# Hybrid encoder block on eight cores: two gate projections of the last part issued ahead of quarter 3's inverse transform, its PSUM banks reordered, two weight slabs loaded behind the parked results

## The edit

`gate_p(0)` and `gate_p(1)` are issued in quarter 3 between `pool_out` and `inverse(3)`. For them to write banks 1 and 3, the inverse of quarter 3 takes its banks in the order 0, 2, 4, 5, 6, 7, 1, 3, and its waits on bank readers move with them: s = 2 to 5 wait for the Silu reads and s = 6 and 7 for the first two Sigmoids. `gate_p(0)` now waits for the last level-1 adds and copies of the forward transform (`l1s` 32, `kx_s` 16) in place of `i_yh` 32 and `p_yp` 32, and of course still for slab 0. The gates 2 to 5 wait for the inverse groups that used their banks. ScalarE does its first two Sigmoids after `f_s` 48, and the wait for `i_y` 32 stands before the third. The buffers `tms` and `tmt` are laid out so that the first two Sigmoids don't write over `itab(3)`. On GpSimd's queue slab 2, and with it slab 3 behind it, is issued only when both loads of `yp` have landed. All else is as before.

```diff
+        def ybank(q, s):
+            return bank((0, 2, 4, 5, 6, 7, 1, 3)[s] if q == 3 else s)
...
         def tms(n):
-            return arf(A_FT + (n % 4) * 1024, 512)
+            return arf(A_FT + ((n % 4 + 4) % 6) * 1024, 512)
 
         def tmt(n):
-            return arf(A_FT + 4096 + (n % 2) * 1024, 512)
+            return arf(A_FT + 2048 + (n % 2) * 1024, 512)
...
-                        if s >= 4:
+                        if q < 3 and s >= 4:
 
                             e.wait_ge(p_sz, 8 * q + (8, 5, 6, 7)[s - 4])
+                        elif q == 3 and 2 <= s < 6:
+                            e.wait_ge(p_sz, 24 + (8, 5, 6, 7)[s - 2])
+                        elif q == 3 and s >= 6:
+                            e.wait_ge(g_sg, s - 5)
...
-                        group(bank(s), pairs).then_inc(i_y, 1)
+                        group(ybank(q, s), pairs).then_inc(i_y, 1)
...
+            def gate_p(n):
+                half, dcl, tb = n // 16, n // 4 % 4, n % 4
+                if n % 16 == 0:
+                    e.wait_ge(ld_ws[2 * half], 16)
+                if n == 0:
+                    e.wait_ge(l1s, 32)
+                    e.wait_ge(kx_s, 16)
+                if n in (2, 3):
+                    e.wait_ge(i_yh, 24 + 2 * n)
+                if n in (4, 5):
+                    e.wait_ge(i_yh, 27 + n)
+                if n >= 4:
+                    e.wait_ge(g_sg, n - 3)
+                group(bank(2 * (n % 4) + 1), [(ws3(2 * half)[:, dcl, j, :], hTr[:, j, tb])
+                                              for j in range(8)]).then_inc(g_g, 1)
...
                 if q < 3:
                     u_proj(q + 1, 0, 0, range(2))
+                else:
+                    gate_p(0)
+                    gate_p(1)
                 inverse(q)
...
-            for n in range(4):
+            for n in range(2, 4):
                 gate_p(n)
...
-            e.wait_ge(i_y, 32)
             for n in range(32):
+                if n == 0:
+                    e.wait_ge(f_s, 48)
+                if n == 2:
+                    e.wait_ge(i_y, 32)
                 e.wait_ge(g_g, n + 1)
...
-                    e.tensor_tensor(out=yhq[:, cc, ts], in0=bank(s), in1=gg(cc)[:, ts], op=ALU.mult).then_inc(i_yh, 1)
+                    e.tensor_tensor(out=yhq[:, cc, ts], in0=ybank(q, s), in1=gg(cc)[:, ts], op=ALU.mult).then_inc(i_yh, 1)
...
                 elif i < 4:
                     e.wait_ge(ly, 64)
+                    if i == 2:
+                        e.wait_ge(ld_yp, 32)
```

## The computation

```python
h = rms_norm(x, g_norm)
proj = h @ w_in + b_in          # hy_in (3 x 1024), hy_z, pl_in, pl_z, and two gates of 1024
gates = sigmoid(proj[..., o4:].reshape(B, L, 2, D))
x0, x1, v = split(centred_short_conv(hy_in, conv_w, conv_b))
y_h = bidir_long_conv(v * x1, k_fwd, k_bwd, hyena_d) * x0 * silu(hy_z)
y_p = multiscale_pool_mixer(pl_in, pool_w, pool_b, pool_scale) * silu(pl_z)
merged = gates[..., 0, :] * (y_h @ w_hyena_out) + gates[..., 1, :] * (y_p @ w_pool_out)
out = rms_norm(x + merged @ w_out, g_final)
```

## The kernel as it stood

| | |
|---|---|
| time, median of 3 runs | 987.44 us (986.91 to 988.02) |
| profiled execution, its own time | 989.65 us |
| its span on the slowest core | 988.1 us (all cores 984.5 to 988.1) |
| TensorE matmul busy on that core | 936.5 us, 95% |
| VectorE, ScalarE, GpSimd busy | 674.6, 428.8, 68.8 us |

### Its profile

One profiled execution on the slowest core, in us unless ns is written; L12 is line 12 of the kernel. 1 busy time (PEld: TensorE's weight loads), 2 busy tenths in 40 slices (PEclk: granted clock), 3 DMA queues, 4 the chain that ended last, 5 costly groups with the idle time before them and its releaser, 6 DMA issues.

```text
span 988.1 us, 15754 instructions; the slowest of 8 cores (984.5 to 988.1 us)
## 1 busy us (share of the span) xinstructions
PE 936.5 (95%) x5628; PEld 540.7 (55%) x5628; DVE 674.6 (68%) x827; ACT 428.8 (43%) x645; POOL 68.8 (7%) x107
## 2 busy tenths in 40 slices
PE   4399999999999999999999999998999999999996
PEld 1364687544578744468754457873444444444442
DVE  3868699978779997869997877999222121122476
ACT  4967534427733535853442774252112212111243
POOL 1000000000000000000000000001000002333200
PEclk9689999999999999999999999999999999999999
DMA  9942210673311186221067212118972235041297
GB/s 276 214 106 40 67 43 23 192 156 88 50 64 44 56 208 158 42 66 44 22 191 157 90 28 65 43 51 224 229 200 43 43 49 122 1 66 20 71 283 244
DMA packets 34624, 103.28 MB, mean 105 GB/s; under 512 B 3246, under 2 KB 6062, under 8 KB 32499
## 3 DMA queue, kind: packets, MB, share of 16 engines
q1 hardware_dynamic: 21651, 78.67, 25.9%
q0 software_dynamic: 12896, 23.60, 16.4%
HBM read 109.06 MB, written 15.73 MB: 126 GB/s over the span
## 4 chain that ended last, share of the span: by engine, by line
PE 82%; DVE 6%; issue 5%; ACT 3%; DMA 2%; DVEq 0%; ACTq 0%; SPq 0%
PE ps L491 79%; DMA out<-s_PW 2%; DVE s_AR L1328 1%; ACT s_AR L997 1%; PE ps L503 1%; DVE s_AR L1318 1%; PE ps L581 1%; DMA s_PW<-zT 1%; PE ps L716 1%; PE ps L515 1%; DVE s_AR L1344 1%; ACT s_AR L884 0%; DVE s_AR L1473 0%; PE ps L722 0%; ACT s_AR L899 0%
## 5 line engine op out<-in xcount | busy, mean ns | idle before, releaser
L491 PE MATMUL ps<-s_AR 128*128 128x256 bf16 (+1 forms) x2304 | 349.2, 309 | 3.4 <-DVE s_AR L1473 2.5
L491 PEld LDWEIGHTS ps<-s_AR 128*128 128x128 bf16 x2304 | 225.1, 98 | 115.7 <-issue 8.0
L491 PE MATMUL ps<-s_HT,s_AR 128*128 128x512 bf16 (+1 forms) x1056 | 233.9, 374 | 1.1 <-DVE s_AR L1522 1.1
L491 PE MATMUL ps<-s_HT,s_PW 128*128 128x512 bf16 x768 | 170.3, 379 | 0.0
L491 PEld LDWEIGHTS ps<-s_HT,s_AR 128*128 128x128 bf16 x1056 | 103.7, 98 | 119.9 <-issue 2.0
L491 PEld LDWEIGHTS ps<-s_HT,s_PW 128*128 128x128 bf16 x768 | 75.0, 98 | 85.4
L1328 DVE SCALAR_TENSOR_TENSOR s_AR<-s_AR,s_par 128x1536 f32<-128x1536 f32 x80 | 99.1, 1281 | 24.9 <-ACT s_AR L1028 13.7
L1530 DVE TENSOR_TENSOR s_AR<-ps,s_AR 128x512 bf16<-128x512 f32 x32 | 22.1, 692 | 89.6 <-PE ps L491 89.6
L1537 DVE TENSOR_TENSOR s_AR<-ps,s_AR 128x512 f32<-128x512 f32 x32 | 22.1, 691 | 88.4 <-PE ps L491 88.4
L1172 ACT ACTIVATE s_AR<-ps,s_par 128x512 f32<-128x512 f32 x32 | 22.0, 688 | 88.6 <-DVE s_AR L1537 78.2
L491 PE MATMUL ps<-s_PW,s_AR 128*128 128x512 bf16 x256 | 59.8, 379 | 0.0
(11 more groups left out here) (126 smaller groups left out, 1018.6 us busy)
## 6 DMA issues: line engine op xcount, KB each, us to landing
s_AR<-ftab SPq DMA_DIRECT2D x32, 512.0 KB, 3.4
s_AR<-itab SPq DMA_DIRECT2D x16, 1024.0 KB, 8.9
s_AR<-x_tiles SPq DMA_DIRECT2D x16, 512.0 KB, 13.7
s_PW<-x SPq DMA_DIRECT2D x16, 512.0 KB, 7.9
out<-s_PW SPq DMA_DIRECT2D x15, 512.0 KB, 6.9
s_PW<-w_in POOLq DMA_DIRECT2D x12, 512.0 KB, 9.7
s_AR<-w_in POOLq DMA_DIRECT2D x8, 512.0 KB, 15.5
yhs<-s_AR SPq DMA_DIRECT2D x4, 1024.0 KB, 6.4
```

The source lines that it names most:

```text
L491: last = e.matmul(out, lhsT=l, rhs=r, start=(start and i == 0), stop=(stop and i == len(pairs) - 1))
```

## Measured

Run time stayed within half a per cent, down by 0.21%.

The changed kernel took 985.99 us (median of 21 runs) against 987.87 us for the kernel before in the same sessions (its three first runs had given 987.44). The ratio is 0.9979, with a 95% interval of 0.9972 to 0.9986: faster by 2.1 us, where 2.5 had been forecast. One execution in some of either kernel is disturbed and much longer; ratios leave these out.

A forecast was written before the change was run, and what follows sets the result against it. TensorE, busy 95% of the span, was taken as the bound. Slowest core 1 gains 2.16 us, plus 0.34 for the clock, so 2.5: 987.44 - 2.5 = 984.9 us, range 982.9 to 987.1.

The forecast's parts named there:

- The waits removed: TensorE's waits ahead of quarter 3's inverse, 2.48 us, and behind it, 1.05 us, were both to go.
- the sum: Per-core gains: at most 5.38, 3.69, 3.78 us on cores 0, 1, 5; with slab 0's wait 5.0, 2.2, 1.8.
- The new wait: TensorE at the two moved gates waits for slab 0: 0.34, 1.53 and 2.03 us on cores 0, 1 and 5.
- the share of 358 GB/s: At this rate per core, tables and slab 0 need 17.6 us and land at 682.3; the trace's 284 GB/s was preferred.
- The forecast case: Late cores wait for slab 0 ahead of the gates, clock stays full: 983.9 to 985.9 us, chance 0.46.
- a rival with 0.18: Clock falls behind slab 0's wait on core 5 or 1: only 0.5 to 1.4 us won, 986.0 to 986.9; chance 0.18.
- T: Distance from the old gate_p(0) to the span's end: 285.77, 285.18 and 283.38 us on cores 0, 1 and 5.
- P: End of quarter 3's last pool_out group: 683.13, 685.41 and 685.82 us on cores 0, 1 and 5.
- The output part giving it back: Rival: cores meet again in the output part and wait for stores; 0.7 us won, 986.8 us, chance 0.12.
- The argument from distances: Cores 0 and 1, 0.6 us apart at gate_p(0), become 3.47 apart, one output tile (3.45), so may meet again.
- The bound of 0.83 us: Largest wait of out_p(0) for the pool results on core 0 without holding slab 2 back; no wait was forecast.
- Costs put at nothing: Moved Silus, Sigmoids, the 1.28 us table load, VectorE's backlog and later slabs 2 and 3 were to cost nothing.

The follow-up runs named there:

- The experiments that bring the slab in time: Changed kernel with slab 0's first quarter loaded separately, 0.9946; with two tables issued behind slab 0, 0.9951; with the quarter and last table behind slab 0, 0.9942.
- the two versions without the hold: Changed kernel with slabs 2 and 3 issued right behind slab 1, ratio 0.9988; the same with slab 0's first quarter as its own load, 0.9985.
- the last experiment: Changed kernel with slab 0's first quarter as its own load and the last inverse table issued behind all of slab 0: ratio 0.9942, 982.35 us.

## Review

### Why the prediction was right, and where it wasn't

**The waits removed.** As forecast: both are gone on all cores, and the distance without losses, 290.1 us, is 3.9 below the 293.94 and 294.02 of before on cores whose clock was kept, against the 3.69 and 3.78 of the sum.

**The new wait.** It came where and on whom it was put, and somewhat longer: forecast 0.3 on leading and 1.5 to 2 on late cores, measured 0 to 0.53 and 1.73 to 2.66, on core 1 2.13 where the sum had 1.53. Going by the landing in the trace was right, and not by the share of 358 GB/s that the Trainium skill states (HBM Reference, Specifications (TRN2)). The experiments that bring the slab in time show that nothing else bound these cores.

**The step that failed** is the clock behind this wait. The forecast case has it at the full level; in the profile it fell on two of the four late cores, for 1.69 us each, and those two set the time. I had this as a rival with 0.18. Count every idle time that the profiles show at the gates and at `out_p(0)`, in the changed kernel and the two versions without the hold: behind those of 1.91 to 3.02 us the clock fell in 7 of 15 cases, behind the 12 of up to 1.73 us in none. If four late cores wait some 2 us and each keeps its clock with a chance of 8 in 15, all four do in 8% of the executions; that is an estimate, and takes the cores as independent. The rival should have had the larger chance.

**What made up for it.** The end of the span was mis-sized too. The sum carried T as it was, with 285.18 us on core 1. In the profile after, core 1 has 8.75 - 6.67 = 2.08 us less from the last matmul to the end, and no core waits for a store. So for core 1 the sum lacked 1.69 us of clock and 0.60 of wait and had 2.08 too much at the end, which nearly cancelled; P was 1.64 earlier, and 985.94 became 984.5. That the forecast of the time came so close is in part luck. Against the median, 2.1 us where 2.5 was said, the clock's share is a likely reason; how much of it is that, and how much the chance of where late cores stand, isn't settled.

**The output part giving it back**: it didn't. The argument from distances doesn't hold. The pairs end 3.5 to 6.2 us apart after the change and VectorE shows no store waits; the waits are 7.5 us in sum on cores 0 and 1 before, 0.6 us apart, and 6.7 and 4.9 on cores 2 and 3 of the last experiment, also 0.65 us apart. In all ten profiles no core of a pair that ends 3.1 us or more apart waited longer than 3.1 us in sum; in closer pairs it was anything from 0 to 7.6. No experiment set this distance, so it is an observation.

**out_p(0).** No wait with the hold, as forecast, the results in 12.9 to 13.7 us, under the 15 said. The bound of 0.83 us without the hold was too low: up to 2.38 us. It came from before's landing on one core, and leading cores elsewhere had less room.

**Costs put at nothing** (Silus, Sigmoids, table load, VectorE's backlog, slabs 2 and 3) were nothing. Two readings behind them were off without harm. Slab 0's slack before was 15.6 to 18.9 us on cores 5, 1 and 0, not 20. And 18 us was not the slowest landing: with all three queued, slab 2 took 24.3 us and slab 3 32.1 on core 0, still less than the 41 they have.

### What to carry to other kernels

Work that is pulled forward into a wait inherits all of its own inputs' arrival times: compare the landing of each of its loads with the new start, on every core, for the late core of a pair, which sets the time, had the slower transfer here (slab 0 took 18.0 to 18.9 us on late cores and 16.1 to 16.8 on leading ones). If only the first part of a load is needed early, give that part a DMA and a semaphore of its own; here that won 3.3 thousandths on top of the 2.1 of the change as it stands. And count time from a point inside the kernel, just ahead of the change, before believing a difference between two profiled spans.

### What was not expected of the hardware

A wait ahead of the same work is followed by a fall of the granted clock in some cores and not in others: 2.66 us without one, 1.96 us with. A fall costs 1.5 to 1.7 us. A load of 1 MB from f32 to bf16 took 9.8 to 12.1 us with two of the four tables held back and 16.1 to 18.9 us with all four issued just ahead of it, and the load of 2 MB on the other queue 12.9 to 13.7 us with one slab beside it and 18.1 to 20.7 with three queued. Two groups of matmuls (3.45 us) could be added to the kernel before with a ratio of 0.9995.
